# RMS norms with their sums in four column groups, and two modulation pieces loaded a stage early

### What does this kernel compute?

```python
for l in range(DEPTH):                                     # DEPTH = 2
    m = silu(cond) @ mod_w[l] + mod_b[l]                   # 6 * D values for each of two conditions
    sh1, sc1, g1, sh2, sc2, g2 = split(m, 6)
    h = rmsnorm(x, norm1[l]) * (1 + sc1) + sh1             # the norm called n1
    x = x + g1 * mixer(h)                                  # four branches, merged by gates and w_out
    h = rmsnorm(x, norm2[l]) * (1 + sc2) + sh2             # the norm called n2
    x = x + g2 * expert_choice_ffn(h)
y = rmsnorm(x, final_norm)                                 # the norm called nf
# rmsnorm(x, g) = x / sqrt(mean(x * x) + 1e-6) * g, the mean over the 1024 features of a token
```

### What does the change do?

The squares go into `h` itself, the even k by ScalarE and the odd k by VectorE. The sums are taken with 32 columns of ones in the four column groups of TensorE, group q for the tokens 160q to 160q+159, all in bank 4. The result is a [128, 160] tile in which the 32 partitions of group q hold the sums of its tokens, and `ms`, `root` and `rstd` work on that. Each is scaled so that a sum over 32 equal rows of `rstd` gives the right value. Four more matmuls (`spread`, 32 rows of ones each, one for each row group) put it on all 128 partitions, in banks 4 to 7. `xn` (in nf: `h`) reads it there, from PSUM and no longer from SBUF.

The two modulation slots of the merge stage now outlive it (`mod_raw`). After its last w_out load SyncE loads pieces 0 and 1 of the next layer into them and waits for both before the stage's end. The n2 stage loads only pieces 2 and 3. The products of all four pieces still stand behind the norm's matmuls on TensorE, now in banks 0 to 3.

```diff
@@ build
-                merge(nc, io, g, layer)
-            norm(nc, g, "n2", ..., ahead=(io, (layer + 1) % DEPTH))
+                with ExitStack() as ahead:
+                    tensor(ahead, "mod_raw", [P, 2, KD, PART_W])
+                    merge(nc, io, g, layer)
+                    norm(nc, g, "n2", ..., ahead=(io, (layer + 1) % DEPTH))
@@ Modulation.products
-        pe.wait_ge(self.raw_loaded[i % n], 16 * (i // n + 1))
+        if i >= self.held:
+            pe.wait_ge(self.raw_loaded[i % n], 16 * (i // n + 1))
@@ norm
+        def quarters(a):
+            return a.rearrange("p (q t) -> p q t", q=4)
+        sums, spread = ps[:, 4, 0:QW], ps[:, 4:8, 0:QW]          # QW = 160
@@ norm, sync
-                for i in range(MOD_A):
+                for i in range(2, MOD_A):
                     part.load(sp, i)
@@ norm, scalar
-            for k in range(KD):
-                if k >= 4:
-                    act.wait_ge(sq_used, k - 3)
-                act.activation(sq[:, k % 4], x[:, k], ACT.Square).then_inc(sq_ready, 1)
+            for k in range(0, KD, 2):
+                act.activation(h[:, k], x[:, k], ACT.Square).then_inc(sq_ready, 1)
@@ norm, tensor
             for k in range(KD):
-                pe.wait_ge(sq_ready, k + 1)
-                pe.matmul(ps[:, 0, :], cst[:, C_ONE:C_ONE + P], sq[:, k % 4, 0:SAMPLE], ...)
-                pe.matmul(ps[:, 1, 0:PROMPT], cst[:, C_ONE:C_ONE + P], sq[:, k % 4, SAMPLE:T], ...).then_inc(sq_used, 1)
+                pe.wait_ge(sq_ready if k % 2 == 0 else vsq_ready, k // 2 + 1)
+                for q in range(4):
+                    last = pe.matmul(sums[32 * q:32 * q + 32], cst[:, C_ONE:C_ONE + 32], quarters(h[:, k])[:, q],
+                                     start=(k == 0), stop=(k == KD - 1))
+            last.then_inc(sums_done, 1)
+            pe.wait_ge(rstd_ready, 1)
+            for q in range(4):
+                last = pe.matmul(spread[:, q], cst[32 * q:32 * q + 32, C_ONE:C_ONE + P], rstd[32 * q:32 * q + 32], start=True, stop=True)
+            last.then_inc(spread_done, 1)
@@ norm, vector
-            v.wait_ge(sq_used, KD)
-            v.tensor_scalar(ms[:], ps[:, 0:2]..., 1.0 / D, EPS, ALU.mult, ALU.add).then_inc(ms_ready, 1)
+            for k in range(1, KD, 2):
+                v.tensor_tensor(h[:, k], x[:, k], x[:, k], ALU.mult).then_inc(vsq_ready, 1)
+            v.wait_ge(sums_done, 1)
+            v.tensor_scalar(ms[:], sums, 32.0 * 32.0 / D, 32.0 * 32.0 * EPS, ALU.mult, ALU.add).then_inc(ms_ready, 1)
             v.wait_ge(root_ready, 1)
             v.reciprocal(rstd[:], root[:]).then_inc(rstd_ready, 1)
-            v.wait_ge(rstd_ready, 1)
+            v.wait_ge(spread_done, 1)
...
-                    v.tensor_tensor(xn[:, k % 4], x[:, k], rstd[:], ALU.mult).then_inc(xn_ready, 1)
+                    v.tensor_tensor(quarters(xn[:, k % 4]), quarters(x[:, k]), spread, ALU.mult).then_inc(xn_ready, 1)
@@ merge, sync (at its end)
+            for i in range(2):
+                sp.wait_ge(part.sums_done, part.n - 1 + i)
+                ... sp.dma_start(part_raw[:, i], src[:, :, i * PART_W:(i + 1) * PART_W]).then_inc(next_loaded, 16)
+            sp.wait_ge(next_loaded, 32)
```

More of the change, by code:

```diff
@@ L206, in build @@
                 tokens.close()
-                merge(nc, io, g, layer)
-            norm(nc, g, "n2", g["gs2"], g["mod"][:, 24:32, :], ahead=(io, (layer + 1) % DEPTH))
+                with ExitStack() as ahead:
+                    tensor(ahead, "mod_raw", [P, 2, KD, PART_W])
+                    merge(nc, io, g, layer)
+                    norm(nc, g, "n2", g["gs2"], g["mod"][:, 24:32, :], ahead=(io, (layer + 1) % DEPTH))
             with ExitStack() as moe:
@@ L300, with __init__ @@
 class Modulation:
-    def __init__(self, io, g, layer, name, sem, sb, first, n, width, slots, bank, banks):
+    def __init__(self, io, g, layer, name, sem, sb, first, n, width, slots, bank, banks, held=0):
         self.io, self.g, self.layer, self.first, self.n, self.width = io, g, layer, first, n, width
         self.bank, self.banks, self.blocks = bank, banks, width // P
-        self.parts = 4 // self.blocks
+        self.parts, self.held = 4 // self.blocks, held
         self.slots = slots
@@ L375 @@
 PART_W, EVERY, FIRST = 512, 3, 5
+QW = T // 4
 def norm(nc, g, name, gain, shift, fetch=None, store=None, keep=None, ahead=None):
@@ L382, in norm @@
     with stage(nc) as (block, sem, sb):
[L383 to L386, removed]
+        ms = sb(name + "_ms", [P, QW])
+        root = sb(name + "_root", [P, QW])
+        rstd = sb(name + "_rstd", [P, QW])
         xn = sb(name + "_xn", [P, 4, T])
-        sq_ready, sq_used, ms_ready, root_ready, rstd_ready, xn_ready, h_ready = (
-            sem(name + s) for s in ("_sq_ready", "_sq_used", "_ms_ready", "_root_ready", "_rstd_ready", "_xn_ready", "_h_ready"))
+        sq_ready, sums_done, ms_ready, root_ready, rstd_ready, spread_done, xn_ready, h_ready = (
+            sem(name + s) for s in ("_sq_ready", "_sums_done", "_ms_ready", "_root_ready", "_rstd_ready", "_spread_done", "_xn_ready", "_h_ready"))
+        vsq_ready = sem(name + "_vector_sq_ready")
+        def quarters(a):
+            return a.rearrange("p (q t) -> p q t", q=4)
+        sums, spread = ps[:, 4, 0:QW], ps[:, 4:8, 0:QW]
         h_prompt_ready, stored, kept = sem(name + "_h_prompt_ready"), sem(name + "_stored"), sem(name + "_x_kept")
@@ L393, in norm @@
             vec_loaded = sem(name + "_vec_loaded")
-            raw = sb(name + "_mod_raw", [P, MOD_A, KD, 512])
-            part = Modulation(io, g, next_layer, name, sem, sb, 0, MOD_A, 512, [raw[:, i] for i in range(MOD_A)], 2, MOD_A)
+            raw = sb(name + "_mod_raw", [P, MOD_A - 2, KD, 512])
+            part = Modulation(io, g, next_layer, name, sem, sb, 0, MOD_A, 512,
+                              [g["mod_raw"][:, i] for i in range(2)] + [raw[:, i] for i in range(MOD_A - 2)], 0, MOD_A, held=2)
         @block.sync
@@ L438, in _ @@
             for k in range(KD):
-                pe.wait_ge(sq_ready, k + 1)
-                pe.matmul(ps[:, 0, :], cst[:, C_ONE:C_ONE + P], sq[:, k % 4, 0:SAMPLE], start=(k == 0), stop=(k == KD - 1))
-                pe.matmul(ps[:, 1, 0:PROMPT], cst[:, C_ONE:C_ONE + P], sq[:, k % 4, SAMPLE:T],
-                          start=(k == 0), stop=(k == KD - 1)).then_inc(sq_used, 1)
+                pe.wait_ge(sq_ready if k % 2 == 0 else vsq_ready, k // 2 + 1)
[7 more added lines that the diff above has]
+            last.then_inc(spread_done, 1)
             if ahead:
@@ L450, in _ @@
         def _(v):
-            v.wait_ge(sq_used, KD)
-            v.tensor_scalar(ms[:], ps[:, 0:2].rearrange("p a b -> p (a b)")[:, 0:T], 1.0 / D, EPS, ALU.mult, ALU.add).then_inc(ms_ready, 1)
+            for k in range(1, KD, 2):
+                v.tensor_tensor(h[:, k], x[:, k], x[:, k], ALU.mult).then_inc(vsq_ready, 1)
+            v.wait_ge(sums_done, 1)
+            v.tensor_scalar(ms[:], sums, 32.0 * 32.0 / D, 32.0 * 32.0 * EPS, ALU.mult, ALU.add).then_inc(ms_ready, 1)
             v.wait_ge(root_ready, 1)
             v.reciprocal(rstd[:], root[:]).then_inc(rstd_ready, 1)
-            v.wait_ge(rstd_ready, 1)
+            v.wait_ge(spread_done, 1)
             for k in range(KD):
                 if shift is None:
-                    v.scalar_tensor_tensor(out=h[:, k], in0=x[:, k], scalar=gain[:, k:k + 1], in1=rstd[:],
+                    v.scalar_tensor_tensor(out=quarters(h[:, k]), in0=quarters(x[:, k]), scalar=gain[:, k:k + 1], in1=spread,
                                            op0=ALU.mult, op1=ALU.mult).then_inc(h_ready, 1)
@@ L1513, in merge @@
         th = sb("gate_tanh_back", [P, THS, T])
-        part_raw = sb("merge_mod_raw", [P, 2, KD, PART_W])
+        part_raw = g["mod_raw"]
+        next_loaded = sem("merge_next_mod_loaded")
         part = Modulation(io, g, layer, "merge", sem, sb, MOD_AHEAD, (MOD_CHUNKS - MOD_AHEAD) * P // PART_W, PART_W,
@@ L1578, in _ @@
                 load_raw(i)
+            for i in range(2):
+                sp.wait_ge(part.sums_done, part.n - 1 + i)
+                src = io["mod_w"][bass.ds((layer + 1) % DEPTH, 1)].rearrange("l (k p) n -> p (l k) n", p=P)
+                sp.dma_start(part_raw[:, i], src[:, :, i * PART_W:(i + 1) * PART_W]).then_inc(next_loaded, 16)
+            sp.wait_ge(next_loaded, 32)
         @block.tensor
```

### Where does the old version spend its time?

One profiled execution on the slowest core, in us unless ns is written; L12 is line 12 of the kernel. 1 busy time (PEld: TensorE's weight loads), 2 busy tenths in 40 slices (PEclk: granted clock), 3 DMA queues, 4 the chain that ended last, 5 costly groups with the idle time before them and its releaser, 6 DMA issues. The chain is left out here.

```text
span 3196.4 us, 44902 instructions
## 1 busy us (share of the span) xinstructions
PE 2791.0 (87%) x17628; PEld 2189.9 (69%) x17628; DVE 2016.8 (63%) x2629; ACT 1449.4 (45%) x1672; POOL 416.3 (13%) x150
## 2 busy tenths in 40 slices
PE   4997999797886999999669889996978589999994
PEld 3995878696764666666459767886878466666662
DVE  2225656756626998998542265566665478988983
ACT  3112544432223777777331134443321257777771
POOL 1001000010010233433010100000100103334310
PEclk7998999898987999999889989998989789999997
DMA  6211212135736999999432112222283779999992
GB/s 234 80 41 63 65 54 65 45 87 199 302 136 260 367 389 387 390 386 386 158 115 74 54 47 56 61 59 62 75 336 145 279 255 384 386 393 384 384 354 74
DMA packets 378679, 644.97 MB, mean 202 GB/s; under 512 B 13072, under 2 KB 124816, under 8 KB 377616
## 3 DMA queue, kind: packets, MB, share of 16 engines
q1 hardware_dynamic: 372368, 621.71, 53.6%
q0 software_dynamic: 6144, 20.98, 2.8%
HBM read 591.13 MB, written 51.51 MB: 201 GB/s over the span
## 5 line engine op out<-in xcount | busy, mean ns | idle before, releaser
L2095 DVE TENSOR_TENSOR w_lo<-expert_raw,w_hi 128x2048 fp32r<-128x2048 f32 x384 | 868.0, 2287 | 90.5 <-ACT w_hi L2045 90.2
L2045 ACT ACTIVATE w_hi<-expert_raw 128x2048 fp32r<-128x2048 f32 x384 | 736.7, 1920 | 337.3 <-PE ps L2001 278.4
L1999 PE MATMUL ps<-w_hi,xe_hi 128*80 128x512 f32 x1024 | 408.2, 399 | 11.2 <-DVE xe_lo L2100 11.2
L2000 PE MATMUL ps<-w_lo,xe_hi 128*80 128x512 f32 x1024 | 404.8, 395 | 0.0
L2001 PE MATMUL ps<-w_hi,xe_lo 128*80 128x512 f32 x1024 | 400.6, 391 | 0.0
L1967 POOL DMA_INDIRECT h<-tok_rows,rows x32 | 263.8, 8242 | 289.7 <-DMA sum_rows<-h,rows 183.1
L539 PE MATMUL ps<-h_hi,in_w_hi 128*128 128x320 f32 x640 | 199.6, 312 | 41.3 <-DVE h_lo L591 41.3
L1999 PEld LDWEIGHTS ps<-w_hi,xe_hi 128*80 128x80 f32 x1024 | 152.4, 149 | 92.4 <-DVE xe_lo L2100 11.7
L818 PE MATMUL ps<-h_hi,attention_gate_w_hi 128*128 128x320 f32 x640 | 206.7, 323 | 9.1 <-DVE attention_gate_w_lo L805 9.1
L2001 PEld LDWEIGHTS ps<-w_hi,xe_lo 128*80 128x80 f32 x1024 | 152.6, 149 | 86.3 <-issue 1.8
L1584 PE MATMUL ps<-branch_mix_hi,merge_w_hi 128*128 128x320 f32 x512 | 165.9, 324 | 51.9 <-DVE merge_w_lo L1663 45.3
(11 more groups left out here) (305 smaller groups left out, 5447.7 us busy)
## 6 DMA issues: line engine op xcount, KB each, us to landing
expert_raw<-in_exp_w_gate SPq DMA_DIRECT2D x64, 2048.0 KB, 10.8
expert_raw<-in_exp_w_up SPq DMA_DIRECT2D x64, 2048.0 KB, 10.2
expert_raw<-in_exp_w_down SPq DMA_DIRECT2D x64, 2048.0 KB, 11.2
merge_mod_raw<-in_mod_w SPq DMA_DIRECT2D x16, 2048.0 KB, 11.7
in_raw<-in_w_mix SPq DMA_DIRECT2D x20, 1024.0 KB, 5.3
attention_gate_raw<-in_w_in SPq DMA_DIRECT2D x80, 256.0 KB, 3.4
gate_tanh_back<-gate_rows SPq DMA_DIRECT2D x64, 320.0 KB, 8.0
n_mod_raw<-in_mod_w SPq DMA_DIRECT2D x8, 2048.0 KB, 15.4
```

Source lines behind the costliest of these rows:

```text
L1999: pe.matmul(ps[0:SLOTS, bank, :], hi[:, k, :], whi[:, s, w, :], start=(k == 0), stop=False)
L2000: pe.matmul(ps[0:SLOTS, bank, :], hi[:, k, :], wlo[:, s, w, :], start=False, stop=False)
L2045: act.activation(whi[:, (2 * i + kh) % SPLIT], raw[:, i % RAW, KH * kh:KH * kh + KH], ACT.Copy).then_inc(hi_ready, 1)
L2095: v.tensor_tensor(wlo[:, s], raw[:, i % RAW, KH * kh:KH * kh + KH], whi[:, s].bitcast(F32), ALU.subtract).then_inc(lo_ready, 1)
```

### How long did it take before?

| | |
|---|---|
| median of 3 runs | 3200.23 us (3194.36 to 3200.39) |
| the profiled execution: its own time | 3198.26 us |
| its span, first to last instruction | 3196.4 us |
| mean granted TensorE clock | 0.930 |
| busy share of the span: TensorE, VectorE, ScalarE, GpSimd | 87%, 63%, 45%, 13% |
| DMA, mean over the span | 202 GB/s |

### What did the forecast say?

Norm stages bound by serial sums, chain and output, n2's end by its modulation products. Savings of 22.1 (n1), 21.4 (n2) and 8.3 (nf), 51.8 us off 3198.26, give 3146.5; plus 2.0 for the median, 3148; range 3141 to 3165.

### Faster or slower?

The edit saved 1.8% of the run time.

| | before | after |
|---|---|---|
| median of the runs, us | 3199.66 (3194.36 to 3200.39, 4 runs) | 3139.93 (3138.55 to 3141.5, 4 runs) |
| profiled execution, us | 3198.26, span 3196.4 | 3139.35, span 3137.5 |
| mean granted TensorE clock | 0.930 | 0.932 |

The ratio is 0.9816, with a 95% interval of 0.9804 to 0.9829: some 60 us faster. The forecast was 3148 with a range from 3141 to 3165. The direction holds, and in n1 and nf the mechanism does too. In n2 the last products wait for data, which the prediction had named as a sign that it is wrong.

A forecast was written before the change was run, and what follows sets the result against it.

The forecast's parts named there:

- Sums, 5.5 us: Norm sums in four column groups at half clock: 5.5 us instead of 12.64 in n1, saving 7.1.
- Chain, 3.2 us: n1, ms to first xn: 1.9 us for ms, root, reciprocal plus 1.3 for the spread, instead of 5.82; saves 2.6.
- Output, 6.95 us: n1 output with VectorE-GpSimd lockstep gone and ScalarE setting the pace: 6.95 us instead of 8.83, saving 1.9.
- its rival (0.08): The lockstep stays, as VectorE still writes SBUF and reads x there: total 3151, chance 0.08.
- n1 of layer 1, 10.5 us: This stage saves only 10.5 us, because the x_keep copy is late next and ends it.
- n2, 10.7 us each: Products start 8.7 us in, run unbroken, and n2 ends at 938.4 instead of 949.05: 10.7 us saved per layer.
- No wait for mod_raw: Sign in n2: products never wait for data, pieces 2 and 3 being in at about 931.
- the 1.8 us more that I held possible: Both n2 stages together save 23.2 us instead of 21.4 if the clock is full all through.
- nf, 8.3 us: Final norm: sums save 5.7 us and chain 2.6, together 8.3; its output step keeps its pace.
- Merge, nothing: The two piece loads moved behind w_out's last loads cost nothing in merge; without cover 10.3 us a layer.
- The median above the profiled execution, 2.0 us: Whole kernel: the median of the runs lies 2.0 us above the profiled execution, taking 3146.5 to 3148.
- the best of clock and spread: Low side of the forecast's own range, 3142 to 3155: best clock and spread take some 6 us off.

The follow-up runs named there:

- the second execution: The changed kernel again, nothing altered, profiled on another chip run: 3139.0 us against 3198.11 before, ratio 0.9814.
- both kernels above: Changed kernel with ScalarE copying the spread to SBUF: xn still reading PSUM 3142.53 us, xn reading the copy in one piece 3150.13 us.
- the run with the copy first: Changed kernel with the copy of x (x_keep) issued as SyncE's first transfer in n1: 3139.68 us, ratio 0.9818.
- the eleven executions of the table: One profiled execution each of before, after, again and eight variants, with norm stage lengths and the stretches between: 3004.3 to 3015.3 us between.
- The three with the old sums: Before, loads alone, and loads plus squares split over ScalarE and VectorE with full-width sums (3192.47 us): stretches between 3009.7, 3011.3, 3015.3 us.
- Both comparisons of medians: Kernel before against the changed kernel, on two occasions: 3199.66 against 3139.93 us, then 3198.11 against 3139.0 us.
- the halves: Against the kernel before, only the two early piece loads (3191.45 us, ratio 0.9987) or only the new norm (3162.53 us, ratio 0.9899).
- the loads alone: Kernel before, its norm unchanged, with two of the four modulation pieces loaded in merge: 3191.45 us against 3197.27, ratio 0.9987.
- the norm alone: Changed kernel's new norm, but all four modulation pieces loaded in n2 and merge as before: 3162.53 us, ratio 0.9899.

### Why was the forecast right in kind and short in size?

- **Sums, 5.5 us:** right. 5.35 in n1, 4.68 in layer 1, 4.92 in n2, 5.21 in nf. Half clock was the right level where the stage began cold; over the matmuls the granted clock was 0.50 in n1 and 0.58 in n2.
- **Chain, 3.2 us:** a step that failed, by its last term. `ms` 0.33, `root` 0.34 and the reciprocal 1.15 are as taken. The spread was taken as 1.3 us with a lower bound of 0.8. From the reciprocal's end to the first `xn` it is 0.68, below the bound, in all five norms of the profile. Two things were mis-sized. The clock was taken as half, and it was full over all five spreads; in the one spread of the second execution that did run at half clock the step took 1.04 us, so the clock is 0.36 of the 0.62. The other 0.26 are the weights, drain and handovers that I added on top. The chain is 2.56 us, 0.64 below the forecast.
- **Output, 6.95 us:** right, 6.78. (0.86 and eight times 0.755 are 6.90 and not 6.95.) The lockstep is gone, so its rival (0.08) is out. That the PSUM operand is the reason fits both kernels above, with the form of `xn` as a rival left.
- **n1 of layer 1, 10.5 us:** 11.48. That x_keep ends the stage was right; the copy was issued 0.7 us into it, not 1.7. The shorter chain gave nothing here.
- **n2, 10.7 us each:** 11.43 each, and the other step that failed. Products began at 7.34 us and not at 8.7. Products 0 and 1 lost some 1.7 us to the clock (5.37 us instead of the 3.70 they took at full clock in the run with the copy first), where 0.9 was taken. "No wait for mod_raw" was wrong: pieces 2 and 3 were taken to be in at 931, 12.2 us into the stage, from 4.2 MB at the full 409 GB/s. The last landing ends 15.0 us into the stage and now sets its end, by 0.55 us. The loads moved 55 and 229 GB/s in the two early windows shown above and 387 in the later ones. So the next term is a transfer. A faster clock up to that wait would have given nothing of the 1.8 us more that I held possible (23.2 instead of 21.4): the second execution shows none gained by it, the run with the copy first 1.7 us lost.
- **nf, 8.3 us:** 9.2, sums 0.3 and chain 0.6 better.
- **Merge, nothing:** right in the two merges of the first profile. With the moved loads 12 of 22 merges were some 2.2 us longer than the rest, and whether the loads have a part in it is open.
- **The median above the profiled execution, 2.0 us:** 0.6. The 2.0 came from three runs of the kernel before, and nothing tied it to the new one.

The stages give 12.36 + 11.48 + 2 x 11.43 + 9.2 = 55.9 us instead of 51.8, and the spans differ by 58.9. So of the 8.5 us between the sum (3146.5 + 2.0) and the result 4.1 lie in the norm stages, 3.0 in stages that the change doesn't touch and 1.4 in the offset of the median. In the norm stages the spread's 0.64 us counts in full in n1 of layer 0 and in nf, and in n2 as far as the landing lets it. Without any one of the three the time would have come inside the range, so the 1.1 us by which it missed say little; the steps named above say more.

The 3.0 are the experts in the first profiled pair: their two stretches were 1.8 and 2.2 us shorter, and the rest 1.0 longer. In the eleven executions of the table the stretches between take 3004 to 3015 us. The three with the old sums have a mean of 3012.1, the eight with the new ones 3007.8. Both comparisons of medians give 59 to 60 us, 3 above the stages, and no run here settles whether that is chance (their intervals reach from 55 to 64 us) or a small gain behind the stages.

The range was too narrow at its low end. It took 6 us for the best of clock and spread, bounded the spread by a sum of parts that overlap, and had no term for how far the untouched stages swing from one execution to the next, some 11 us in the table, which is as wide as all the rest.

### What carries over to other kernels?

When two paths of a stage end close together, price each alone and both together: here the halves gave 5.8 and 34.7 us, and the whole 59. Compare a stage together with the one ahead of it, too: with the loads alone n2 was 4.5 us shorter, while the merge ahead of it was 2.2 us longer. Before moving work ahead, look at which landing is fixed; a TensorE that gets to the wait sooner may pay for it with its clock. A price read at half clock is not compared with one at full clock. Narrow reductions belong in all four column groups, and the steps behind them then run on a quarter of the columns.

### What did the runs show of the hardware?

- After waits of TensorE for data of 0.55, 1.88 and 2.22 us the piece behind them ran at full clock (1.95 us), after 2.57, 3.22, 3.35 and 3.57 us slowly (3.33, 3.21, 3.60 and 3.00 us). The length of the wait alone doesn't decide: in the norm alone the first piece took 3.41 us after a wait of 0.75, and before the change the last one took 3.64 after 1.36, with the clock at 0.50 already.
- 32 f32 matmuls of 32 rows by 160 columns: in four column groups 2.79 us at full clock and 4.50 at half, in one 8.88 at full clock. Four spreading matmuls: in four row groups 0.55 us at full clock and 0.92 at half, in one 2.50 at half.
- The reciprocal on f32 takes 4.15 us for 640 columns and 1.15 for 160, and 4.14 for 640 on 32 partitions.
- A VectorE product over 640 columns takes 0.74 to 0.76 us whether its second operand lies in SBUF or, written in four pieces, in four PSUM banks (3.03 / 4 and 5.94 / 8), but only in the first form does it hold GpSimd up: 1.10 against 0.45 us for the same GpSimd operation.
- After the same idle time of TensorE in the middle of merge (8 to 10 us) the clock is full again 102 or 105 us into the stage, and the stage takes 158 or 160.6 us.
